# Projecting vg before u, and a tail ordered by deadlines, in a hybrid decoder step

## The diff under test

The order of two projections is swapped: vg is projected for all nine tiles first, into nine buffers, and u follows tile by tile beside the layer norm, mixing and norm of m. The layer norm's sum, variance and square root are formed for three tiles at once (stage_s). In the tail, operations carry deadlines, by which the scheduler then orders them with a slack of 0; the last down projection takes the sums of squares of h on ScalarE, into the bank that it has just read; the nine norms are spread, five before or between the first gates and four later, into slots 0 to 4; the fourth block of gate weights goes into the memory of slots 5 to 8 instead of ring region 0; the embedding product stays in its PSUM banks 0 to 3 and the gates use banks 4 and 5. The scheduler counts 1.3 us for each change of ScalarE's function table, and SLACK is 0.5 instead of 1.0 in all other windows.

```diff
-SLACK = 1.0
-TABLE = 0.0
+SLACK = 0.5
+TABLE = 1.3
...
+        slack = 0.0 if any(o.dl is not None for o in ops) else SLACK
         ready = {i: 0.0 for i in range(n) if ndep[i] == 0}
...
+                u = t
+                if ops[i].tab is not None and ops[i].tab != efree.get("table"):
+                    t += TABLE
+                cand.append((t, u, i))
                 if bt is None or t < bt:
                     bt = t
             best = None
-            for (t, i) in cand:
-                if t <= bt + SLACK:
-                    k = (-bl[i], i)
+            for (t, u, i) in cand:
+                if u <= bt + slack:
+                    k = (-1e4 - bl[i] if ops[i].dl is None else ops[i].dl, i)
                     if best is None or k < best[0]:
                         best = (k, i, t)
...
-        Wu = [win(1, T_U, "u0"), win(2, T_U + 1, "u1")]
+        Wvg = [win(1, T_VG, "vg0"), win(2, T_VG + 1, "vg1")]
...
-        Wvg = [win(0, T_VG, "vg0"), win(3, T_VG + 1, "vg1")]
+        Wu = [win(0, T_U, "u0"), win(3, T_U + 1, "u1")]
 
 
         gu, r_ = RM.T([128, NT, 1024], BF16)
         Bgu = [S.bufs(2, "gu%d_" % t, [part(r_, 2048 * t, 2048)] * 2) for t in range(NT)]
-        for half in range(2):
-            for t in range(NT):
-                bank, Bb = tok_proj(t, Wu[half])
-                ACT(gu[:, t, half * 512:(half + 1) * 512], bank[:], AF.Gelu_apprx_tanh, [Bb], [Bgu[t][half]], 512)
-        Wo = [ring_load(1, w_out[0], "o0"), ring_load(2, w_out[1], "o1")]
...
-        gv, Bgv = pair([128, 1024], F32, "gv", 2)
+        MI.T([128, 16], F32)
+        gv, Bgv = pair([128, 1024], F32, "gv", 2, "l", None, NT)
...
         def stage_a(t):
-            gi = t % 2
             for half in range(2):
                 bank, Bb = tok_proj(t, Wvg[half])
-                ACT(gv[gi][:, half * 512:(half + 1) * 512], bank[:], AF.Gelu_apprx_tanh, [Bb, Bst[gi]], [Bgv[gi][half], Bsth[gi][half]],
-                    512, accum_out=st[gi][:, half:half + 1])
-                yield
+                ACT(gv[t][:, half * 512:(half + 1) * 512], bank[:], AF.Gelu_apprx_tanh, [Bb], [Bgv[t][half], Bst[t][half]],
+                    512, accum_out=st[:, half, t:t + 1])
+            ACT(mn[t % 2], gv[t], AF.Square, Bgv[t], [Bmn[t % 2], Bst[t][2]], 1024, scale=1.0 / 32, accum_out=st[:, 2, t:t + 1])
+
+        def stage_s(t0, t1):
+            ts_ = range(t0, t1)
+            col = lambda j: st[:, j, t0:t1]
+            bb = lambda j: [Bst[t][j] for t in ts_]
+            TT(col(3), col(0), col(1), ALU.add, bb(0) + bb(1), bb(3), t1 - t0)
+            TS(col(3), col(3), 1.0 / 1024, None, ALU.mult, None, bb(3), bb(3), t1 - t0)
+            TT(col(4), col(3), col(3), ALU.mult, bb(3), bb(4), t1 - t0)
+            TT(col(4), col(2), col(4), ALU.subtract, bb(2) + bb(4), bb(4), t1 - t0)
+            RSTD(col(5), col(4), bb(4), bb(5))
...
+        def u_proj(t):
+            for half in range(2):
+                bank, Bb = tok_proj(t, Wu[half])
+                ACT(gu[:, t, half * 512:(half + 1) * 512], bank[:], AF.Gelu_apprx_tanh, [Bb], [Bgu[t][half]], 512)
...
-            run_streams(G_(stage_a, t + 2), G_(stage_b, t + 1), stage_c(t))
+            stage_a(t)
+            if t % 3 == 2:
+                stage_s(t - 2, t + 1)
+        Wo = [ring_load(1, w_out[0], "o0"), ring_load(2, w_out[1], "o1")]
+        stage_b(0)
+        for t in range(NT):
+            if t + 1 < NT:
+                stage_b(t + 1)
+            u_proj(t)
+            stage_c(t)
+            if t > 0:
+                stage_d(t - 1)
+        stage_d(NT - 1)
...
+                if sq is not None:
+                    ACT(bk[:], hs, AF.Square, [Bh[t][db]], [Bbk, sq[1]], 512, scale=float(D) ** -0.5, accum_out=sq[0][:, db:db + 1])
...
+        Wpg = {}
+        t_, b_ = ring_load(1, w_pg[0], "pg0")
+        Wpg[0] = ([t_[:, 0:8, :], t_[:, 8:16, :]], [b_])
+        t_, b_ = ring_load(2, w_pg[1], "pg1")
+        Wpg[1] = ([t_[:, 0:8, :], t_[:, 8:16, :]], [b_])
+        pg3 = [c_[:, 5:9, :, :].rearrange("p t k j -> p (t k j)").rearrange("p (k n) -> p k n", k=8) for c_ in (catO, catM)]
+        Bpg3 = S.bufs(2, "w_pg3_")
+        for v in range(2):
+            S.dma("pool", pg3[v].rearrange("p (q k) n -> p q (k n)", q=2), w_pg[3, 2 * v:2 * v + 2].rearrange("q p n -> p q n"),
+                  writes=[Bpg3[v]] + [(BcatO, BcatM)[v][t] for t in range(5, 9)])
+        Wpg[3] = (pg3, Bpg3)
...
+        def at(d, f, *a):
+            S.dl = d
+            f(*a)
+            S.dl = None
+        T0, TP = 31.2, 17.2
         for t in range(NT):
-            ffn2([NFB - 1], t)
-            g_norm1(t)
-            if t > 0:
-                g_norm2(t - 1)
-        g_norm2(NT - 1)
-        Wpg.append(ring_load(0, w_pg[3], "pg3"))
-        MI.l = m_tail[0]
-        MI.r = MI.hi - 5 * 8 * KB // 4
+            at(3.5 * t, ffn2, [NFB - 1], t, (fss[:, t, :], Bfss[t]))
+            if t < 5:
+                at(3.5 * t + 5 if t == 0 else T0 + TP * (t - 1), g_norm1, t)
+                at(3.5 * t + 6 if t == 0 else T0 + TP * (t - 1) + 1, g_norm2, t)
...
+        junk, r_ = MI.T([128, 512], BF16, "r")
+        Bjunk = S.buf("junk", r_)
+        RING[0].release((RING[0].lo, RING[0].hi))
+        sig, Bsig = pair([128, 512], F32, "sig", None, "l", RING[0], 4)
+        gfin, r_ = RING[0].T([128, D], F32)
+        Bgfin = S.buf("gfin", r_)
+        bcast(gfin, Bgfin, g_fin)
...
-            gb, Bgb = nextpf()
-            dense(gb[:], lambda k: fTv(k, t, t + 1), lambda k: w[:, k, :], 16, [Bw] + Bf[t], [Bgb], 512)
+            gb, Bgb = pf[4 + scn[0] % 2], Bpf[4 + scn[0] % 2]
+            dense(gb[:], lambda k: fTv(k, gsl(t), gsl(t) + 1), lambda k: w[k // 8][:, k % 8, :], 16, Bw + Bf[gsl(t)], [Bgb], 512)
...
+            for db in range(4):
+                pk, Bpk = pf[db], Bpf[db]
+                STT(pk[:], pk[:], s_[:, 5:6], gpl[:, db * 512:(db + 1) * 512], ALU.mult, ALU.mult, [Bpk, Bs_, Bgpl], [Bpk], 512)
...
-            pk, Bpk = pes[t][db]
-            s_, Bs_ = pst[t % 2], Bpst[t % 2]
-            STT(z[j], pk[:], s_[:, 5:6], gpl[:, db * 512:(db + 1) * 512], ALU.mult, ALU.mult, [Bpk, Bs_, Bgpl], [Bz[j]], 512)
-            held.discard(Bpk)
-            TT(sig[i], z[j], sig[i], ALU.mult, [Bz[j], Bsig[i]], [Bsig[i]], 512)
+            pk, Bpk = pf[db], Bpf[db]
+            TT(sig[i], pk[:], sig[i], ALU.mult, [Bpk, Bsig[i]], [Bsig[i]], 512)
...
+        order_ = (0, 1, 3, 2)
+        for t in range(NT):
+            b = T0 + TP * t
+            at(b, gate, t, order_[0])
+            if t == 0:
+                for n_, db in enumerate(order_[1:]):
+                    at(b + 3.5 * n_ + 3.5, gate, t, db)
+            at(b + 4.5 if t else b + 12, pe, t)
+            at(b + 9, mix, t, order_[0])
+            for n_, db in enumerate(order_[1:]):
+                if t > 0:
+                    at(b + 3.5 * n_ + 3.5, gate, t, db)
+                at(b + 3.5 * n_ + 10, mix, t, db)
+            at(b + TP + 8, final, t)
+            if t + 5 < NT:
+                at(T0 + TP * (t + 4), g_norm1, t + 5)
+                at(T0 + TP * (t + 4) + 1, g_norm2, t + 5)
```

More of the change, by code:

```diff
@@ L67 @@
 class Op:
-    __slots__ = ("kind", "e", "fn", "reads", "writes", "kb", "cost", "prev", "nb", "boost")
+    __slots__ = ("kind", "e", "fn", "reads", "writes", "kb", "cost", "prev", "nb", "boost", "tab", "dl")
     def __init__(self, kind, e, fn, reads, writes, kb, cost, prev, nb, boost):
         self.boost = boost
+        self.tab = None
+        self.dl = None
         self.kind, self.e, self.fn, self.reads, self.writes = kind, e, fn, reads, writes
@@ L113, in _touch, with op @@
         return prev
-    def op(self, e, fn, reads=(), writes=(), cost=None, boost=0.0):
+    def op(self, e, fn, reads=(), writes=(), cost=None, boost=0.0, tab=None):
         if cost is None:
@@ L119, in op @@
         self.pend.append(Op("op", e, _snap(fn), list(reads), list(writes), None, float(cost), prev, 0, boost + self.bst))
+        self.pend[-1].tab = tab
+        self.pend[-1].dl = self.dl
     def dma(self, e, out, in_, reads=(), writes=(), key=None, after=(), boost=0.0):
@@ L278, in _order @@
                 fin[i] = bt + o.cost
+                if o.tab is not None:
+                    efree["table"] = o.tab
             order.append(i)
@@ L291, in _order @@
         self.model = tmax
-        print("[model] window of %d ops: %.1f us; engines %s" % (n, tmax, {k: round(v, 1) for k, v in efree.items()}))
-        self.efree = {}
+        print("[model] window of %d ops: %.1f us; engines %s" % (n, tmax, {k: round(v, 1) for k, v in efree.items() if k != "table"}))
+        self.efree = {"table": efree.get("table")}
         return order
@@ L361, in c_mm @@
     return k * max(0.06, n / 2400.0 + 0.0025)
+TAB = {AF.Exp: "exp", AF.Ln: "exp", AF.Silu: "silu", AF.Gelu_apprx_tanh: "gelu", AF.Sigmoid: "sig"}
 def build_nc():
@@ L445, in ACT @@
```

(138 more changed lines are left out.)

14 lines of the change are left out of this document (removed).

## What the kernel has to compute

```python
z = rmsnorm(h, g_mix) @ w_in
q, k, v, r, alow, u, vg = split_cols(z, IN_SIZES)        # 512 512 1024 1024 16 1024 1024
# A: gated linear attention over q, k, v with decay from alow
o = rmsnorm(o, g_gla_norm).reshape(Bn, T, GLA_WIDTH) * silu(r)
# B: gMLP
u = gelu(u)
vn = layernorm(gelu(vg), g_gmlp_ln, b_gmlp_ln)
m = rmsnorm(chunk_spatial_gate(u, vn, w_s, b_s), g_gmlp_out)   # u * (W_s vn + b), 128-token chunks
h = h + concatenate([o, m]) @ w_out
gate, up = split_cols(rmsnorm(h, g_ffn) @ w_ffn_in, (5632, 5632))
h = h + (silu(gate) * up) @ w_ffn_out
h = h + rmsnorm(p @ w_ple, g_ple) * sigmoid(rmsnorm(h, g_ple_gate) @ w_ple_gate)
y = rmsnorm(h, g_final)
```

## Where the time went without the edit

| | before |
|---|---|
| median of 3 runs | 1901.52 us (1901.48 to 1902.72) |
| profiled execution: own time, span of its slowest core | 1899.92 us, 1898.2 us |
| spans of the eight cores | 1890.2 to 1898.2 us |
| mean granted TensorE clock, core 0 | 0.987 |
| TensorE (PE) busy | 1789.9 us, 94% of the span |
| VectorE (DVE) busy | 785.0 us, 41% |
| ScalarE (ACT) busy | 527.2 us, 28% |
| GpSimd (POOL) busy | 130.8 us, 7% |
| chain that ended last, by engine | PE 80%, ACT 5%, DVE 5%, DMA 5%, issue 4% |

### One profiled run, no edit

One profiled execution on the slowest core, in us unless ns is written; L12 is line 12 of the kernel. 1 busy time (PEld: TensorE's weight loads), 2 busy tenths in 40 slices (PEclk: granted clock), 3 DMA queues, 4 the chain that ended last, 5 costly groups with the idle time before them and its releaser, 6 DMA issues.

```text
span 1898.2 us, 26917 instructions; the slowest of 8 cores (1890.2 to 1898.2 us)
## 1 busy us (share of the span) xinstructions
PE 1789.9 (94%) x10027; PEld 951.3 (50%) x10124; DVE 785.0 (41%) x1243; ACT 527.2 (28%) x898; POOL 130.8 (7%) x133
## 2 busy tenths in 40 slices
PE   4898889889989999999999999999999999998997
PEld 2454444444444456656565656565555555544443
DVE  6554522641472441151515151515151515176676
ACT  5844323642660230000000000000000000027676
POOL 0001211210210000000000000000000000000000
PEclk9899999999999999999999999999999999999999
DMA  9940574354563554334444343535343434364222
GB/s 259 232 101 23 153 181 97 58 97 91 126 134 103 89 89 81 54 62 73 66 68 71 64 74 60 78 60 81 59 79 55 80 65 72 51 106 91 60 83 89
DMA packets 42326, 171.56 MB, mean 90 GB/s; under 512 B 3156, under 2 KB 4564, under 8 KB 38488
## 3 DMA queue, kind: packets, MB, share of 16 engines
q0 software_dynamic: 29376, 108.94, 36.2%
q1 hardware_dynamic: 12824, 60.91, 9.5%
HBM read 259.90 MB, written 18.87 MB: 147 GB/s over the span
## 4 chain that ended last, share of the span: by engine, by line
PE 80%; ACT 5%; DVE 5%; DMA 5%; issue 4%; POOL 0%; SPq 0%; DVEq 0%; ACTq 0%; POOLq 0%
PE pf L483 78%; ACT arena L445 3%; DVE arena L455 2%; DMA arena<-xp 2%; DVE arena L463 1%; DMA arena<-w_pg 1%; PE pb L493 1%; DMA arena<-st 1%; DVE arena L730 1%; ACT L476 1%; ACT L445 1%; DMA sso<-arena 1%; ACT arena L449 0%; DVE arena L452 0%; ACT arena L476 0%
## 5 line engine op out<-in xcount | busy, mean ns | idle before, releaser
L483 PE MATMUL pf<-arena 128*128 128x384 bf16 (+4 forms) x9255 | 1743.3, 351 | 68.2 <-DVE arena L463 14.2
L483 PEld LDWEIGHTS pf<-arena 128*128 128x128 bf16 (+1 forms) x9352 | 901.8, 99 | 890.7 <-issue 101.5
L455 DVE TENSOR_TENSOR arena<-pf,arena 128x512 f32<-128x512 f32 (+3 forms) x641 | 418.9, 660 | 817.5 <-PE pf L483 765.6
L445 ACT ACTIVATE arena<-pf 128x384 bf16<-128x384 f32 (+4 forms) x310 | 159.0, 525 | 1009.3 <-PE pf L483 992.9
L445 ACT ACTIVATE arena<-arena 128x2048 bf16<-128x2048 f32 (+6 forms) x131 | 144.1, 1109 | 130.3 <-DVE arena L455 84.0
L455 DVE TENSOR_TENSOR arena<-arena 128x512 f32<-128x512 f32 (+6 forms) x139 | 102.3, 753 | 59.9 <-ACT arena L445 24.2
L463 DVE SCALAR_TENSOR_TENSOR arena<-arena 128x2048 bf16<-128x2048 f32 (+4 forms) x67 | 118.4, 1775 | 5.6 <-DVE arena L478 1.0
L184 POOL DMA_DIRECT2D arena<-w_f x55 | 39.0, 710 | 1006.8 <-PE pf L483 977.5
L449 ACT COPY arena<-pb 128x1024 bf16<-128x1024 bf16 x71 | 70.1, 1001 | 87.2 <-PE pb L493 87.1
L493 PE MATMUL pb<-arena 128*128 128x128 bf16 x772 | 60.3, 232 | 27.2 <-DVE arena L478 9.9
L459 POOL TENSOR_TENSOR arena<-arena 128x1024 f32<-128x1024 f32 x30 | 65.3, 2181 | 271.7 <-ACT arena L449 138.7
(11 more groups left out here) (30 smaller groups left out, 92.7 us busy)
## 6 DMA issues: line engine op xcount, KB each, us to landing
arena<-w_f POOLq DMA_DIRECT2D x44, 1024.0 KB, 10.9
arena<-w_f POOLq DMA_DIRECT2D x11, 2048.0 KB, 17.4
arena<-xm SPq DMA_DIRECT2D x18, 1024.0 KB, 11.5
arena<-w_tok POOLq DMA_DIRECT2D x8, 2048.0 KB, 24.9
y<-arena SPq DMA_DIRECT2D x18, 512.0 KB, 3.6
arena<-xp SPq DMA_DIRECT2D x8, 1024.0 KB, 17.7
arena<-st SPq DMA_DIRECT2D x16, 512.0 KB, 4.7
sso<-arena SPq DMA_DIRECT2D x16, 512.0 KB, 3.7
```

The source lines that it names most:

```text
L445: S.op("act", lambda: nc.scalar.activation(out=out, in_=in_, func=func, **kw), reads=reads, writes=writes, cost=c_act(n, ptr) + (0.17 if " ...
L455: S.op("dve", lambda: nc.vector.tensor_tensor(out=out, in0=a, in1=b, op=op), reads=reads, writes=writes, cost=c_dve(n, rate))
L483: ins = nc.tensor.matmul(o, lhsT=l, rhs=r, start=st, stop=sp_)
```

## A guess before measuring

The prediction took TensorE to bound the kernel, busy for nearly the whole span. Its terms, 7 (gMLP) + 9 (tail) - 2 (new stalls) - 1 (debit) = 13 us, took 1901.5 to 1888 us, range 1876 to 1903.

## Timing with the edit

The edit hardly moved the run time (-0.43%).

| | before | after |
|---|---|---|
| median, range | 1901.52 us (1901.48 to 1902.72) | 1894.66 us (1892.88 to 1896.28, 7 runs) |
| ratio to before, same chip | | 0.9957, 95% interval [0.9943, 0.9971] |
| profiled execution: own time, slowest core's span | 1899.92, 1898.2 us (core 0) | 1896.28, 1895.0 us (core 6) |
| mean granted TensorE clock of that core | 0.987 | 0.978 |
| TensorE busy | 1789.9 us | 1787.0 us |

The change makes the kernel faster by 0.43% (0.29 to 0.57%), 8.2 us of 1901.5; the two medians of the table differ by 6.9 us. The forecast was 1888 us, 13 us less. A ratio is taken over the undisturbed runs alone: in the others one die or both ran slower, whatever the kernel.

What follows compares the result with a forecast made beforehand.

Steps and rivals of the forecast that it cites:

- about 7 us back: gMLP, 520 to 560 us, 8.6 us idle: u projections kept as filler beside short layer-norm and VectorE chains return about 7 us.
- The debit: Linear attention: vg results land in memory it still holds, so its loop loses filler from u, costing about 1 us.
- the dangers with a slower end: Reordered first window and a ScalarE nearly as busy as TensorE in the tail stall TensorE: near 1908 us; slower 0.13.
- 9 back: Tail, 1700 to 1760 us: earlier fourth gate block, earlier gates and spread norms return 9 of some 13 us.
- perhaps 2 us of new stalls: Tail: per-tile norms share ScalarE with sigmoids and squares, each root costs a 1.28 us table load; perhaps 2 us lost.
- The drain after the last matmul: End of the kernel: the drain, taken as 19 us with 5.2 of TensorE work, stays within 1 us.

## Afterwards

### Why the prediction was right in its direction and wrong in its sum

The forecast was 13 us less, by four terms; 8.2 were measured. The main cause of the gap is a wait that no term held: TensorE stood 24 to 27 us near 401 us, on every core, behind VectorE, which stood in its order at products that nobody needed yet, until a 16 KB transfer landed 30.8 us after its issue behind 4 MB of weights. With those products moved, and TensorE's order the same, the kernel took 1866.4 to 1867.9 us, 33 us less than before. So the change held some 33 us and gave 25 back in this one place. That the measured 8.2 us lie as near to the forecast as they do is luck: the scheduler's constants gave 21.5 us that the sum did not have, the wait took 25 that it did not have, and the two nearly cancel.

- gMLP, "about 7 us back" with u as filler: right, and its size too. With the old scheduler constants, the waiting products moved out of the way and the tail's 4.6 us taken off, the swap gave 8.7 us, and 500 to 650 us went from 141.6 to 148.2 us of TensorE work on the same core.
- The debit, "that loop loses filler that u gave it, about 1 us", because the vg results land in memory still held: the step that failed. ScalarE did wait 12.7 us for that memory, but the PSUM banks absorbed it. The loss came from VectorE's order, 25 us by the ratios. The prediction read which memory the new buffers share, but asked neither where the load of the small matrix now comes in the queue (0.7 us behind the second of two 2 MB loads, where it had been 33.8 us behind) nor what stands behind that matrix in VectorE's order.
- The scheduler's constants (the slack and the cost of a table change) stood in the sum with nothing, and among the dangers with a slower end. Alone they took 21.5 us off, the largest part of all: TensorE in 300 to 400 us went from 90.3 to 97.9 us busy. Their size could not be read from the profile; that idle time stood there to be closed could: 300 to 400 us, in the linear attention, had 10 us idle, and in this part of the kernel the prediction looked only at the 8.6 in the gMLP.
- The tail, "9 back" and "perhaps 2 us of new stalls": the mechanism was right, and TensorE ended 12.9 us sooner from equal work (medians of the cores). The table loads, expected to cost, became fewer: 9 roots' loads instead of 14 from 1700 to 1880 us.
- "The drain after the last matmul (19 us with 5.2 of TensorE work) stays within 1 us": wrong, 13.0 us became 21.5. The 19 us were a misreading: they are the length of the last window, 1880 to 1899 us, and the last matmul ended at 1885.2. Where TensorE had been the last to be ready, now the chain of the last tile is: one set of four banks holds the embedding, so its matmuls wait for the mixing of the tile before, then four squares, a root, four scalings and the final norm of tile 7 stand ahead of tile 8's first product. With that final norm put behind, the end took 19.1 us instead of 21.8. The tail's part of the change alone was worth 4.6 us, where the forecast had 7.

The Trainium skill, on the page "DMA: Bandwidth & Descriptors", section "Two DMAs through the same engine are not ordered", says that descriptors in one queue of a DMA engine start in order but are pipelined. The trace is in line with it: 30.8 us for 16 KB issued 0.7 us behind two large loads, 8.5 us where it was issued 33.8 us behind them. By the fit on this page of the Trainium skill (section "Anatomy of one DMA — SWDGE (gpsimd) path") a transfer of 16 KB alone is 2.0 us, an estimate that no run here shows.

Not settled: whether the swap alone would make the wait. It is there with the swap and the constants together (24.4 to 27.2 us without the new tail), and it is not there with the constants alone: VectorE stood 16.6 us for the small transfer, but the last linear-attention products had run before, and TensorE stayed busy. The small transfer's place right behind the large loads comes with the swap: with the old constants it was issued 0.7 us behind them too and took 26.3 to 30.0 us, with the constants alone 11.7 us behind them and 18.1 to 22.5 us. But the swap with the old constants was run only with the waiting products moved.

### What to carry to other kernels

When a change moves a large load, look what small transfer now stands behind it on the same queue, and which engine executes an operation on that small tile ahead of something urgent: here an engine that works in order made a 16 KB constant, late behind 4 MB, hold up TensorE for 24 to 27 us. A reordering by scheduler constants is a change of its own and can be larger than the part that has a story; time it alone. In a tail, count from the last matmul to the end as well as to the last matmul: here 8.5 of the 13 us saved on the bottleneck were given back because the engines behind it became the last.

### What the runs showed of the hardware

The wait cost more than its length. After the idle stretch TensorE's first matmuls ran slower; the chain of waits of the changed kernel (core 6; start, length, what) has the same number of matmuls twice:

```profile
428.32 6.97 PE pf L498 x18
...
473.29 3.88 PE pf L498 x18
```

And the window in which most of the first of them lie:

```profile
428.00:434.00 6.00, 5.68 (x14) 2.11 (x15) 1.34 (x4) 0.00 (x0) 0.00 (x0) 0.50 0.00 0
```

The granted clock was 0.50 from 428 to 434 us, the lower of the two levels, 1.2 GHz, after 27.2 us in which TensorE did nothing, and 0.98 from 434 to 440; 6.97 against 3.88 us is 3.1 us on top of the wait. With the waiting products moved the clock was 1.00 from 400 to 440 us.
